# Column sums of the adaLN products: 32 by 32 block turns on VectorE and one folding product on TensorE, in place of eight TensorE transposes

## Time and profile before

| | before |
|---|---|
| median of 3 runs | 2834.31 us (2833.95 to 2834.79) |
| profiled execution: own time / span | 2833.67 us / 2831.9 us |
| TensorE products (PE), busy | 2772.7 us, 98% |
| TensorE weight loads (PEld), busy | 2293.6 us, 81% |
| VectorE (DVE), busy | 1701.1 us, 60% |
| ScalarE (ACT), busy | 901.4 us, 32% |
| mean granted TensorE clock | 0.994 of full speed |
| chain of work that ended last | PE 84%, DVE 4%, ACT 2% |

### The profile page before, as it was taken

The page is one execution under the profiler, slowest core; times in us unless marked ns, Lnnn a source line. Parts: engine busy times, 40 slices in busy tenths (PEclk is TensorE's granted clock), DMA queues, the critical chain, the costliest instruction groups (busy, mean ns, idle before and its releaser), DMA issues.

```text
span 2831.9 us, 33121 instructions
## 1 busy us (share of the span) xinstructions
PE 2772.7 (98%) x12983; PEld 2293.6 (81%) x12983; DVE 1701.1 (60%) x1740; ACT 901.4 (32%) x831; POOL 7.0 (0%) x15
## 2 busy tenths in 40 slices
PE   6999999999999999999999899999999999999998
PEld 4778888888888888888888788887888888888886
DVE  6866756566665756665756843465565555555556
ACT  6631211212121222121212522354453333333333
POOL 0000000000000000000000000000000000000000
PEclk9999999999999999999999999999999999999999
DMA  9956555545454657677765432442355555555553
GB/s 311 306 195 188 178 148 163 163 147 172 145 170 136 186 156 252 199 237 212 237 189 172 121 110 90 134 108 81 116 173 186 186 192 192 185 186 191 189 185 131
DMA packets 408016, 496.83 MB, mean 175 GB/s; under 512 B 19090, under 2 KB 277512, under 8 KB 407176
## 3 DMA queue, kind: packets, MB, share of 16 engines
q1 hardware_dynamic: 407196, 493.10, 55.7%
q0 software_dynamic: 496, 2.63, 0.3%
q10 hardware_dynamic: 252, 0.10, 0.0%
HBM read 493.69 MB, written 2.10 MB: 175 GB/s over the span
## 4 chain that ended last, share of the span: by engine, by line
PE 84%; DVE 4%; ACT 2%; issue 2%; DMA 1%; DVEq 0%; ACTq 0%; SPq 0%
PE py L952 8%; PE py L954 8%; PE py L953 8%; PE pg L952 5%; PE pu L954 5%; PE pg L954 5%; PE pg L953 5%; PE pu L953 5%; PE pu L952 5%; PE py L1404 2%; PE py L1406 2%; PE py L1405 2%; ACT wh L563 2%; PE pg L1385 1%; PE pg L1387 1%
## 5 line engine op out<-in xcount | busy, mean ns | idle before, releaser
L1464 DVE TENSOR_TENSOR wl<-raw,wh 128x2048 fp32r<-128x2048 f32 x342 | 783.9, 2292 | 824.3 <-ACT wh L563 824.2
L563 ACT ACTIVATE wh<-raw 128x2048 fp32r<-128x2048 f32 x342 | 654.2, 1914 | 1338.6 <-PE py L954 487.9
L952 PE MATMUL py<-ah,wh 128*128 128x512 f32 x704 | 275.7, 392 | 1.2 <-DVE xy L1624 1.2
L954 PE MATMUL py<-ah,wl 128*128 128x512 f32 x704 | 274.1, 389 | 0.0
L953 PE MATMUL py<-al,wh 128*128 128x512 f32 x704 | 273.9, 389 | 0.0
L952 PE MATMUL pu<-hh,wh 128*128 128x512 f32 x656 | 255.8, 390 | 0.0
L952 PE MATMUL pg<-hh,wh 128*128 128x512 f32 x656 | 255.5, 389 | 0.0
L954 PE MATMUL pg<-hh,wl 128*128 128x512 f32 x656 | 255.3, 389 | 0.0
L954 PE MATMUL pu<-hh,wl 128*128 128x512 f32 x656 | 255.3, 389 | 0.0
L953 PE MATMUL pu<-hl,wh 128*128 128x512 f32 x656 | 255.2, 389 | 0.0
L953 PE MATMUL pg<-hl,wh 128*128 128x512 f32 x656 | 255.2, 389 | 0.0
(11 more groups left out here) (422 smaller groups left out, 4609.0 us busy)
## 6 DMA issues: line engine op xcount, KB each, us to landing
raw<-in_ffn_w_in SPq DMA_DIRECT2D x170, 1024.0 KB
chunk<-in_ada_w SPq DMA_DIRECT2D x189, 512.0 KB, 3.9
raw<-in_ffn_w_out SPq DMA_DIRECT2D x88, 1024.0 KB
raw<-in_ada_w SPq DMA_DIRECT2D x64, 512.0 KB
raw<-in_mix_w_in SPq DMA_DIRECT2D x30, 1024.0 KB
accc<-in_ada_w SPq DMA_DIRECT2D x35, 512.0 KB, 4.6
raw<-in_mix_w_out SPq DMA_DIRECT2D x16, 1024.0 KB
war<-in_ffn_w_in SPq DMA_DIRECT2D x16, 384.0 KB, 5.2
```

The costliest lines, as they stand in the source:

```text
L563: nc.scalar.activation(wh[:, slot % 2, :], raw[:, slot, :], ACT.Copy).then_inc(wh_ready, 1)
L952: mm(out_ap, w[0], xh_ap, start=first, stop=False, skip_group_check=True)
L954: return mm(out_ap, w[1], xh_ap, start=False, stop=last, skip_group_check=True)
L1464: tt(wl[:, slot % 2, :], raw[:, slot, :], wh[:, slot % 2, :].bitcast(F32), ALU.subtract).then_inc(wl_ready, 1)
```

```diff
-            def turn_sums(v, consumed, a):
-                pe.wait_ge(chunk_free, consumed + 1)
-                pe.wait_ge(pa_free, v + 1)
-                for j in range(8):
-                    ins = nc.tensor.transpose(pab[j // 4][:, (j % 4) * P:(j % 4 + 1) * P], a[:, j * P:(j + 1) * P], ident)
-                ins.then_inc(ada_summed, 1)
+            def column_sums(v):
+                pe.wait_ge(sums_ready, v + 1)
+                mm(pa[:, 0:32], fold32[:], s32[:], start=True, stop=True).then_inc(ada_summed, 1)
...
                     if units == 3 and s == 9:
-                        pe.wait_ge(x_folded, KT)
-                        turn_sums(19, CHUNK0 + 3 * SINGLE_CHUNKS + KT, accl)
+                        column_sums(19)
...
+            for q in range(4):
+                ins = nc.vector.tensor_reduce(fold32[:, 32 * q:32 * q + 32], eyes[:, 0, :].rearrange("p (q r) -> p r q", r=32), AX.X, ALU.add)
+            ins.then_inc(z_ready, 1)
             ve.wait_ge(csh_ready, 1)
...
+            def block_sums(v, n, a):
+                ve.wait_ge(chunk_free, n + 1)
+                ve.wait_ge(pa_free, v + 1)
+                for k, b in enumerate(pab):
+                    ins = nc.vector.transpose(b[:], a[:, k * 512:(k + 1) * 512])
+                ins.then_inc(z_ready, 1)
+                ve.wait_ge(z_ready, v + 2)
+                for k, b in enumerate(pab):
+                    ins = nc.vector.tensor_reduce(s32[:, 16 * k:16 * k + 16], b[:].rearrange("p (c q) -> p c q", q=32), AX.X, ALU.add)
+                ins.then_inc(sums_ready, 1)
+
             def take_sums(v, m, off):
                 ve.wait_ge(ada_summed, v + 1)
-                for k, b in enumerate(pab):
-                    ins = nc.vector.tensor_reduce(red[:, 4 * k:4 * k + 4], b[:].rearrange("p (j q) -> p j q", q=P), AX.X, ALU.add)
-                ins.then_inc(red_ready, 1)
-                ve.wait_ge(red_ready, v + 1)
-                tt(m[:, ds(off, 8)], red[:], bt[:, ds(off, 8)], ALU.add).then_inc(pa_free, 1)
+                for q in range(4):
+                    rows_ = slice(32 * q, 32 * q + 32)
+                    ins = tt(m[rows_, ds(off, 8)], pa[rows_, 0:32].rearrange("p (t q) -> p t q", q=4)[:, :, q], bt[rows_, ds(off, 8)], ALU.add)
+                ins.then_inc(pa_free, 1)
...
+                    if units == 0 and s == 9:
+                        block_sums(0, KT, accl)
                     if units == 0 and s == 10:
                         take_sums(0, ml, 8 * KT)
+                    if units == 1 and s == 7:
+                        block_sums(i * 2 - 1, i * KT + KT, accl)
                     if units == 1 and s in (8, 9):
                         take_sums(i * 2 + (s - 9), (ml, mc)[s - 8], i * 8 + 3 * 8)
+                        if s == 8:
+                            block_sums(i * 2, i * KT + KT, accc)
+                    if units == 2 and s in (3, 8):
+                        half = s // 8
+                        block_sums(i * 2 + (half - 1), i * SINGLE_CHUNKS + (CHUNK0 - PAIRS0 * SINGLE_CHUNKS + (half + 1) * KT), accl)
...
+                    if units == 3 and s == 8:
+                        block_sums(19, CHUNK0 + 3 * SINGLE_CHUNKS + KT, accl)
                     if units == 3 and s == 9:
                         take_sums(19, ml, 8 * KT + 8)
```

More of the change, by code:

```diff
@@ L205, in build @@
     act = sm("act", [P, TOK])
+    fold32 = at("fold32", [P, P], F32, small[0])
     rms = sm("rms", [P, TOK])
@@ L224, in build @@
     lt = sm("lt", [P, 4, 2 * HEADS])
+    s32 = at("s32", [P, 32], F32, small[0])
     mx = sm("mx", [P, 16])
@@ L231, in build @@
     ysd = sm("ysd", [P, 2, 2, HEADS])
-    red = sm("red", [P, 8])
     ssn = sm("ssn", [P, 2, 4])
@@ L271, in build @@
     chunk_free = sem("chunk_free")
-    ada_summed = sem("ada_summed")
+    ada_summed, sums_ready = sem("ada_summed"), sem("sums_ready")
     vec_turned = sem("vec_turned")
@@ L278, in build @@
     y_done, y_free = sem("y_done"), sem("y_free")
-    x_turned, red_ready = sem("x_turned"), sem("red_ready")
+    x_turned, z_ready = sem("x_turned"), sem("z_ready")
     sq_ready, ss_added, ss_done = sem("sq_ready"), sem("ss_added"), sem("ss_done")
@@ L1014, in group @@
                     if units == 0 and s == 11:
-                        turn_sums(0, KT, accl)
+                        column_sums(0)
                     if units == 1 and s in (9, 10):
-                        turn_sums(i * 2 + (s - 10), i * KT + KT, (accl, accc)[s - 9])
+                        column_sums(i * 2 + (s - 10))
                     if units == 2 and s in (5, 10):
                         half = s // 10
-                        turn_sums(i * 2 + (half - 1), i * SINGLE_CHUNKS + (CHUNK0 - PAIRS0 * SINGLE_CHUNKS + (half + 1) * KT), accl)
+                        column_sums(i * 2 + (half - 1))
                     if units == 3 and s == 9:
-                        pe.wait_ge(x_folded, KT)
-                        turn_sums(19, CHUNK0 + 3 * SINGLE_CHUNKS + KT, accl)
+                        column_sums(19)
                     pe.wait_ge(wl_ready, i * GSLABS + (m0 + s + 1))
```

## The result

The changed kernel takes 2875.54 us (median of 4 runs, 2873.52 to 2875.63) against 2834.55 us before (2833.95 to 2835.65): a ratio of 1.0141, interval [1.0128, 1.0153], 41 us slower. The forecast was 2856 us, range 2845 to 2864. The direction was right; the rise forecast, 22 us, is about half of the 41 us measured, and the measured time lies outside the range.

What follows compares the result with a forecast made beforehand. TensorE, busy 98% of the span, was taken to bound the kernel where the change acts. Delays less savings, 9 + 7 + 2.4 + 9.2 - 5.4 = +22 us, gave 2856 us, range 2845 to 2864.

Steps and rivals of the forecast that it cites:

- Bound by TensorE, and the exchange on TensorE: First FFN: TensorE busy 98% of the span; one product of about 0.25 us replaces eight transposes of 0.89 us per set.
- Groups 1 to 6, first set: VectorE's block of about 2.7 us delays the eviction to near 342.3; TensorE restarts 1.5 us later, 6 x 1.5 = 9 us.
- Group 0 and the second sets of groups 7 to 9: Same squeeze ahead of the evictions, once per group: 2.4 us in the first group, 3 x 2.3 = 7 us in the three later.
- The last set: Last group: TensorE needs the sums at 1539.9 us, VectorE has them ready near 1549.8; 9.2 us net, largest single cost.
- The sets that were thought to have room: Nine sets where VectorE's block was to cost no wait, saving 0.6 us each, 5.4 us.
- The rival of the prediction: VectorE's block falls into its idle time everywhere, only the 13 us of transposes are seen, 2821 us; faster given 0.05.

## Why the prediction was right in direction and wrong in size

**Main cause of the outcome.** The first FFN has 11 groups of 12 slabs of weights, and in them 20 sets of column sums: one in group 0, one in group 10, two in each group between. The new 2.6 us block of VectorE stands ahead of work that TensorE is about to need. TensorE waits 32.9 us for the sums in 14 of 20 sets, and works at half clock behind six of these waits, which costs 11.5 us more. With the same instructions, and only the block, the product and the addition of the bias moved one slab later (in the last group the product alone), the kernel took 2824.0 us: 52 us below the change as made and 0.4% below the kernel before. So the exchange itself saves some 11 us, and two positions in program order cost 52 us; the difference is the 41 us measured.

**Bound by TensorE, and the exchange on TensorE.** Right. The forecast put one product at 0.25 us in place of 0.89 us of transposes, 0.64 us saved per set of column sums; measured where the sums were ready, 0.13 in place of 0.79 (counted to the next product's start), 0.66 us saved.

**Groups 1 to 6, first set.** The forecast was a restart 1.5 us later, because the block of four instructions of about 0.7 us pushes the eviction past the moment at which TensorE wants the bank. Measured 1.7 us, six times. Moving the product alone changed nothing: TensorE then idled 2.34 us for the eviction instead, and the same 2.73 us lay between the products. Moving the block behind the evictions removed it.

**Group 0 and the second sets of groups 7 to 9.** Forecast 2.4 us once and 2.3 us three times; measured 2.7 and 6.7 us in all.

**The last set.** Forecast 9.2 us, because TensorE needs the sums one slab earlier than VectorE's order can give them; measured 9.5 us. With only this product moved one slab later the kernel took 2862.9 us, 12.7 us less; in the traces this wait and the low clock behind it make 12.8 us.

**The sets that were thought to have room.** Nine sets were to save 0.6 us each. Six did (0.66 us). The three first sets of groups 7 to 9 did not: VectorE ends their block 0.7 us after TensorE gets there, and they cost 0.27 us each. VectorE is idle for 4.6 us in that place (in group 7 before the change, from 1088.65 to 1093.28 us), but only the first 2.0 us lie ahead of TensorE's need at 1090.65, and the block takes 2.6. That is 2.6 us of the miss.

**The step that failed: the clock.** The sum priced each wait at its own length. The granted clock was 0.994 before and 0.988 after, and the products behind six waits began 0.43 us apart instead of 0.227 us, for 1.5 to 2.9 us of loss each, 11.5 us more than at the full clock in all. In the kernel before, a wait of 7.2 us put in alone cost 10.0 us. All waits together, net of the savings, were 25.9 us where the forecast had 22, which alone would still lie in its range; with the 11.5 us of clock they are 37.4, and the measured difference of the spans is 39.8 us. The term was missing, not mis-sized: 2856 us and 11.5 us are 2867.5 us, above the range's end of 2864.

**The rival of the prediction,** that the block would fall into idle time everywhere and leave only the saving (2821 us), was wrong for the change as made. It describes the reordered kernel well (2824.0 us).

**Left open.** 1.2 us of the difference lie ahead of the first set; 0.5 us of them are a later first load, and the kernel with only a wait added, which is the kernel before up to 1541 us, was itself 2.2 us later at the first set in its trace. No cause in the change was shown. In which cases a short wait brings the clock down, and for how long, is open too.

## What to carry to other kernels

When work moves from the bottleneck engine to one that looks idle 40% of the time, its place in that engine's order decides: look at what stands right behind it, and when the bottleneck engine wants that. A consumer that stood on an old producer's result has to move with the new producer; here one line was worth 12.7 us. Price a wait of a busy TensorE of a few microseconds or more as the wait plus the work behind it at half clock: here 2.8 us on top of 9.7, 2.8 on top of 7.2, and 1.5 to 2.9 us on top of 2.6 to 2.8 us.

## What the runs showed of the hardware

- The clock falls behind shorter waits than I would have priced. In the changed kernel it fell behind all four waits of 2.63 to 2.80 us in groups 0 and 7 to 9, and behind one of six waits of 1.74 us; with the products moved later, behind three of six waits of 2.34 us and all four of 3.12 to 3.48 us. With only the last product moved, it fell behind two of the six waits of 1.74 us, and at the second sets of groups 7 to 9 (2.64 to 2.73 us) behind two of three. The same program point in equal groups can go either way. How long it stays down differs too: at the wait of some 4 us just behind group 10 the products ran slowly for 2.9 us in the kernel before (wait 3.7 us), for 4.8 us in the changed kernel (4.0 us) and for 5.8 us with the last product moved (4.6 us).
- VectorE's turn of 32 by 32 blocks of 128x512 f32 from SBUF into PSUM took 0.68 to 0.73 us, as long as the reduction of the same size. The Trainium skill, page "VectorE: DVE Perf Modes", section on the three transpose paths, says that this unit turns blocks of 32 by 32 only; that is what makes the extra product over the four partition groups necessary, and that product cost 0.13 us. Its table names SBUF as the destination; here the turns wrote PSUM.
- The f32 product of 128x32 is recorded as two products and two weight loads (40 records for 20 sets).
